# Small loads first, bias rows from a bf16 copy, and another order of the first loads in a transformer block on 8 cores

**Profile.** The page is one execution under the profiler, slowest core; times in us unless marked ns, Lnnn a source line. Parts: engine busy times, 40 slices in busy tenths (PEclk is TensorE's granted clock), DMA queues, the critical chain, the costliest instruction groups (busy, mean ns, idle before and its releaser), DMA issues.

```text
span 1358.5 us, 20199 instructions; the slowest of 8 cores (1353.1 to 1358.5 us)
## 1 busy us (share of the span) xinstructions
PE 1252.3 (92%) x6826; PEld 588.7 (43%) x6826; DVE 627.5 (46%) x849; ACT 649.8 (48%) x924; POOL 200.4 (15%) x174
## 2 busy tenths in 40 slices
PE   0599798999999999998899999979999999999997
PEld 0344344445454553332344444434444444444445
DVE  0549665655565333444322223653443443443457
ACT  0258788889889417777322223853003103202343
POOL 3000355310045001000342320010000000000000
PEclk9889899999999999999899999999999999999999
DMA  9993756130283206020462333383223205000015
GB/s 170 213 122 55 136 135 125 48 63 1 32 119 83 33 0 55 1 28 34 97 76 28 32 59 93 94 118 69 31 26 68 31 1 92 3 1 1 1 62 187
DMA packets 97507, 89.12 MB, mean 66 GB/s; under 512 B 37200, under 2 KB 83072, under 8 KB 97280
## 3 DMA queue, kind: packets, MB, share of 16 engines
q0 software_dynamic: 72640, 51.03, 28.3%
q1 hardware_dynamic: 24768, 36.81, 8.5%
HBM read 127.02 MB, written 8.41 MB: 100 GB/s over the span
## 4 chain that ended last, share of the span: by engine, by line
PE 85%; DVE 5%; ACT 4%; issue 4%; DMA 2%; SPq 1%; DVEq 0%; ACTq 0%; POOL 0%; POOLq 0%
PE psb L468 85%; ACT arena L473 3%; DVE arena L477 2%; DVE arena L496 1%; DMA arena<-sinks 1%; DVE arena L1045 1%; SPq L276 1%; DVE psb L477 0%; DMA scr<-arena 0%; DVE arena L500 0%; ACT L473 0%; DVE arena L486 0%; DVEq L315 0%; ACTq L315 0%; POOL arena L477 0%
## 5 line engine op out<-in xcount | busy, mean ns | idle before, releaser
L468 PE MATMUL psb<-arena 128*128 128x512 bf16 (+7 forms) x6826 | 1252.3, 347 | 98.4 <-ACT arena L473 52.8
L468 PEld LDWEIGHTS psb<-arena 128*128 128x128 bf16 (+3 forms) x6826 | 588.7, 101 | 761.8 <-issue 216.0
L473 ACT ACTIVATE arena<-psb 128x1024 bf16<-128x1024 f32 (+5 forms) x595 | 434.2, 787 | 413.9 <-PE psb L468 411.0
L477 DVE TENSOR_TENSOR arena<-psb,arena 128x512 f32<-128x512 f32 (+2 forms) x222 | 145.1, 660 | 276.3 <-ACT arena L473 181.4
L477 DVE TENSOR_TENSOR arena<-arena 128x512 bf16<-128x512 f32 (+3 forms) x150 | 111.1, 742 | 159.8 <-ACT arena L473 159.3
L496 DVE SCALAR_TENSOR_TENSOR arena<-psb,arena 128x512 f32<-128x512 f32 (+1 forms) x168 | 121.8, 725 | 136.0 <-PE psb L468 135.8
L473 ACT ACTIVATE arena<-arena 128x512 f32<-128x512 f32 (+4 forms) x211 | 139.3, 675 | 89.0 <-DVE arena L496 63.8
L473 ACT ACTIVATE arena<-psb,arena 128x512 f32<-128x512 f32 (+2 forms) x113 | 79.9, 709 | 156.9 <-PE psb L468 143.2
L500 DVE CAST arena<-psb 64x512 bf16<-64x512 f32 (+1 forms) x134 | 92.1, 688 | 86.2 <-PE psb L468 84.9
L477 POOL TENSOR_TENSOR arena<-arena 128x512 bf16<-128x512 f32 (+1 forms) x56 | 96.9, 1730 | 229.3 <-DVE arena L477 113.0
L1045 DVE RECIPROCAL arena<-psb 64x512 f32<-64x512 f32 x20 | 67.1, 3355 | 26.5 <-PE psb L468 25.9
(11 more groups left out here) (14 smaller groups left out, 32.9 us busy)
## 6 DMA issues: line engine op xcount, KB each, us to landing
arena<-w_ff POOLq DMA_DIRECT2D x16, 1024.0 KB, 10.9
arena<-ada_w POOLq DMA_DIRECT2D x12, 1024.0 KB, 15.1
arena<-xo SPq DMA_DIRECT2D x16, 512.0 KB, 4.8
arena<-xo SPq DMA_DIRECT2D x4, 2048.0 KB, 8.1
out<-arena SPq DMA_DIRECT2D x12, 512.0 KB, 3.0
arena<-xo POOLq DMA_DIRECT2D x4, 1024.0 KB, 29.5
arena<-xs POOLq DMA_DIRECT2D x4, 1024.0 KB, 31.9
arena<-xs SPq DMA_DIRECT2D x8, 512.0 KB, 4.4
```

Source lines behind the costliest of these rows:

```text
L468: S.op("pe", lambda e: e.matmul(out, lhsT=lhsT, rhs=rhs, start=start, stop=stop), reads=R, writes=Wr, sig=sig, cost=cost_of("pe", out, lhsT))
L473: S.op("act", lambda e: e.activation(out=out, in_=in_, func=func, **kw), reads=R, writes=Wr, cost=cost_of("act", out))
L477: S.op(eng, lambda e: e.tensor_tensor(out=out, in0=in0, in1=in1, op=op), reads=R, writes=Wr, cost=cost_of(eng, out, in0, in1))
```

**Timings so far.**

| | before |
|---|---|
| median time of 3 runs | 1360.99 us (the lowest 1359.23) |
| the profiled execution's own time | 1360.09 us |
| its span on the slowest core (core 5) | 1358.5 us |
| spans of the 8 cores | 1353.1 to 1358.5 us |
| granted TensorE clock, mean of each core | 0.981 to 0.984 |
| PE / DVE / ACT / POOL busy | 92% / 46% / 48% / 15% |
| share of PE in the chain that ended last | 85% |
| busy tenths of PE in the first six of 40 slices (34 us each) | 0 5 9 9 7 9 |
| PE busy in 58 to 80 us, and granted clock there | 17.91 us, 0.57 |

**Reference program.**

```python
# per sequence: x (4096, 1024), c (1024,); B = 4
mod = silu(c) @ ada_w + ada_b                      # (B, 6*1024)
sh1, sc1, ga1, sh2, sc2, ga2 = split(mod, 6)
h = rmsnorm(x, g1) * (1 + sc1) + sh1
proj = h @ w_in                                    # latents, SWA q/k/v, gates
y_mla = mla_attention(q_lat, kv_lat, k_rope, ...)  # 8 heads, causal
y_swa = swa_attention(q_s, k_s, v_s, sinks, rel_bias)
# swa: softmax over [scores + bias, sink], the sink column is dropped after it
merged = sigmoid(gl_a) * (y_mla @ w_o_mla) + sigmoid(gl_b) * (y_swa @ w_o_swa)
x = x + ga1 * (merged @ w_o)
h = rmsnorm(x, g2) * (1 + sc2) + sh2
x = x + ga2 * (square(relu(h @ w_ff1)) @ w_ff2)
return rmsnorm(x, gf)
```

**Change tried.** Five edits. The small loads of `hv`, `relT`, `eoh` and the sinks are recorded ahead of the load of the projection weights `wkvxf`. The exponential of the sinks on ScalarE now names `bvk` as something it reads, so that it comes after the bias rows. The bias rows are computed from `wkvb`, a bf16 copy of the weights that ScalarE makes in two halves, times `sh1s`, which is `sh1` split into a bf16 part and the rest of it (two columns, added by a `reduce_sum`), where they were float32 matmuls of one column. The loads of x groups 0 and 1 both come ahead of pieces 0 and 1 of `ada_w`, where group 1 came behind them. The output staging `ost` takes the memory of `h2` in place of a buffer of its own.

```diff
--- before.py
+++ after.py
@@ -553,20 +553,21 @@
         S.dma("sp", adab, adab_d, "c1", writes=["adab"])
         S.dma("sp", gains, gains_d, "c2", writes=["gains"])
 
-        def kc_src(w, c0, c1):
-            return w.rearrange("(kc p) n -> p kc n", p=128)[:, :, c0:c1]
-
-        KVC = 192
-        QC = 256
-        o_wf = A.alloc(8 * (KVC + QC) * 4, 0, 0, "wkvxf")
-        wkvxf = V(o_wf, F32, 8 * (KVC + QC), [8, KVC + QC])
-        S.dma("sp", wkvxf, kc_src(win_d, 0, QC + KVC), "wkvx", writes=["wkvxf"])
         S.dma("sp", hv, hv_d, "c4", writes=["hv"])
         S.dma("sp", relT[0:32, :], relT_d, "c5", writes=["relT"])
         S.dma("sp", eoh[0:32, :], eoh_d, "c6", writes=["eoh"])
         for gg in range(2):
             S.dma("sp", esink[64 * gg:64 * gg + 64, :], sinks_d[:, 8 * gg:8 * gg + 8].partition_broadcast(64), "c8",
                   writes=["esink"], group=True)
+
+        def kc_src(w, c0, c1):
+            return w.rearrange("(kc p) n -> p kc n", p=128)[:, :, c0:c1]
+
+        KVC = 192
+        QC = 256
+        o_wf = A.alloc(8 * (KVC + QC) * 4, 0, 0, "wkvxf")
+        wkvxf = V(o_wf, F32, 8 * (KVC + QC), [8, KVC + QC])
+        S.dma("sp", wkvxf, kc_src(win_d, 0, QC + KVC), "wkvx", writes=["wkvxf"])
 
         o_ada0 = A.alloc(4 * 8192, 0, 0, "ada0")
         ada0 = [V(o_ada0 + i * 8192, BF16, 8 * 512, [8, 512]) for i in range(4)]
@@ -589,10 +590,11 @@
             S.dma("pool", xbs[i % NXB], src.rearrange("(kc p) n -> p kc n", p=128)[:, :, 512 * g:512 * g + 512],
                   ("xst", i % NXB), writes=[("xst", i % NXB)])
 
-        x_load(0)
+        for i in range(2):
+            x_load(i)
         for i in (0, 1):
             ada0_load(i)
-        for i in range(1, NXB):
+        for i in range(2, NXB):
             x_load(i)
         S.dma("pool", ident_bf, ident_d, "c9", writes=["ident"])
         o_mask = A.alloc(3 * 128 * 2, 0, 3.5, "masks")
@@ -663,17 +665,27 @@
         MODS = [("mod", i) for i in range(4)]
         stt(gm1, modT[:, 8:16], 1.0, g1T, ALU.add, ALU.mult, [("mod", 2), ("mod", 3), "gains"], ["gm1"])
         bvk = cons(F32, 4)
+        sh1s = cons(BF16, 16, [8, 2])
+        o_wb = A.alloc(8 * (KVC + QC) * 2, 0, 0, "wkvb")
+        wkvb = V(o_wb, BF16, 8 * (KVC + QC), [8, KVC + QC])
+        for q in range(2):
+            act(wkvb[:, 4 * q:4 * q + 4, :], wkvxf[:, 4 * q:4 * q + 4, :], AF.Copy, ["wkvxf"], [("wkvb", q)])
+        cp("dve", sh1s[:, :, 0], sh1, [("mod", 0), ("mod", 1)], [("sh1s", 0)])
+        tt("dve", sh1s[:, :, 1], sh1, sh1s[:, :, 0], ALU.subtract, [("mod", 0), ("mod", 1), ("sh1s", 0)], [("sh1s", 1)])
         blk_of = ((0, 0, 128), (1, 128, 128), (2, 256, 128), (3, 384, 64))
         for (col, c0, M) in blk_of:
             for kc in range(8):
-                mm(PS(6)[0:M, col:col + 1], wkvxf[:, kc, c0:c0 + M], sh1[:, kc:kc + 1], kc == 0, kc == 7,
-                   ["wkvxf", ("mod", 0), ("mod", 1)], [("ps", 6)])
-            cp("dve", bvk[0:M, col:col + 1], PS(6)[0:M, col:col + 1], [("ps", 6)], ["bvk"])
+                mm(PS(6)[0:M, 2 * col:2 * col + 2], wkvb[:, kc, c0:c0 + M], sh1s[:, kc, :], kc == 0, kc == 7,
+                   [("wkvb", kc // 4), ("sh1s", 0), ("sh1s", 1)], [("ps", 6)], sig=(kc == 7 and col == 3))
+        for (c0, c1, M) in ((0, 3, 128), (3, 4, 64)):
+            S.op("dve", lambda e, c0=c0, c1=c1, M=M: e.reduce_sum(
+                out=bvk[0:M, c0:c1], in_=PS(6)[0:M, 2 * c0:2 * c1].rearrange("p (a b) -> p a b", b=2),
+                axis=mybir.AxisListType.X), reads=[("ps", 6)], writes=["bvk"], cost=0.2)
         mm(PS(6)[0:16, 0:128], relT[0:32, :], eoh[0:32, :], True, True, ["relT", "eoh", "bvk"], [("ps", 6)])
         memset("pool", wtab[0:16, :], NEG * 8.0, ["wtab"])
         act(wtab[0:16, 127:255], PS(6)[0:16, 0:128], AF.Copy, [("ps", 6)], ["wtab"], scale=8.0)
         S.dma("sp", scr_d, wtab[0:16, :], "c11", reads=["wtab"], writes=["scr"])
-        act(esink, esink, AF.Exp, ["esink"], ["esink"])
+        act(esink, esink, AF.Exp, ["esink", "bvk"], ["esink"])
         o_wx = A.alloc(8 * (KVC + QC) * 2, 0, 1, "wx")
         wx = V(o_wx, BF16, 8 * (KVC + QC), [8, KVC + QC])
         for kc in range(8):
@@ -1418,7 +1430,9 @@
         u = V(o_u, BF16, 8 * T, [8, T])
         it = 0
         it2 = 0
-        o_ost = A.alloc(2 * 8 * 512 * 4, 9, 9, "ost")
+        o_ost = o_h2
+        if S.live:
+            S.region(o_ost, 2 * 8 * 512 * 4, ["ost"])
 
         def final_apply(q, kcs=range(8)):
             c0, w = segs[q]
```

More of the change, by code:

```diff
@@ L554, in build_program @@
         S.dma("sp", gains, gains_d, "c2", writes=["gains"])
+        S.dma("sp", hv, hv_d, "c4", writes=["hv"])
+        S.dma("sp", relT[0:32, :], relT_d, "c5", writes=["relT"])
+        S.dma("sp", eoh[0:32, :], eoh_d, "c6", writes=["eoh"])
+        for gg in range(2):
+            S.dma("sp", esink[64 * gg:64 * gg + 64, :], sinks_d[:, 8 * gg:8 * gg + 8].partition_broadcast(64), "c8",
+                  writes=["esink"], group=True)
         def kc_src(w, c0, c1):
@@ L563, in build_program @@
         S.dma("sp", wkvxf, kc_src(win_d, 0, QC + KVC), "wkvx", writes=["wkvxf"])
[L564 to L569, removed]
         o_ada0 = A.alloc(4 * 8192, 0, 0, "ada0")
```

**Estimate beforehand.** The prediction took TensorE's waits in the first 100 us, fed by one load queue, as the bound. Earlier start 9 us plus bias rows 13 us, less 7 us, made 15 us: 1346 us, 8 times in 10 between 1334 and 1357.

**After the run.** Change in run time: -0.69%.

The kernel after takes 1349.90 and 1350.38 us in two runs; two others, in which cores ran at a mean granted clock of 0.81 to 0.93, are left out, as such runs are of every comparison. Its ratio to the kernel before is 0.9931, 95% interval 0.9907 to 0.9955. Of about 1360 us that is 9.4 us. The span of the profiled execution goes from 1358.5 to 1348.3 us.

A forecast was written before the change was run, and what follows sets the result against it.

The forecast's parts named there:

- the main term: First 100 us, TensorE: the float32 bias block, about 15 us at half clock, becomes about 1.5 us in bf16; 13 us out.
- The earlier start: Start of the kernel: without the sink-load wait, the first projection starts near 35 to 38 us instead of 46; about 9 us.
- The delay of pieces 0 and 1: Load queue of `ada_w` and x groups: pieces 0 and 1 land some 10 us later, so bias rows wait until about 60 us.
- The deduction of 7 us: Same queue feeds every x group: late bias rows, and groups 2 and 3 still landing at 70 to 78 us, cost 7 us.
- the two terms: First 100 us: earlier first projection, about 9 us, and shorter bias block, 13 us; together 22 us, not fully additive.
- The way to the other side: New scheduler order or buffer overlaps make ScalarE or VectorE wait for late pieces 0 and 1; all given back, 1364 us.
- the staging buffer: Output staging, now in the memory of `h2`: claimed to lie under no wait; no gain or loss counted.
- ScalarE's copies: Copies on ScalarE in the first stage, some 3 us: claimed to fall into its idle time.

**Why the prediction was right, and where its sum was off.**

The prediction forecast 15 us less (1346 us, range 1334 to 1357); 9.4 us less were measured (0.9931, 0.9907 to 0.9955). The direction and the range held, and the main term was the right one, but the sum was too large by over half of what was measured.

**The main cause is the bias rows.** In float32 they were four blocks of matmuls with copies between them, 61.80 to 75.96 us on the slowest core, at half of TensorE's full clock, and TensorE's in-order queue and every group's tail stood behind them. With the bf16 bias rows alone on the kernel before, the kernel took 1350.7 us, ratio 0.9930, all that the whole change gave; with float32 rows put back into the changed kernel it took 1356.8 us, ratio 0.9981. The prediction had 13 us for this term, from four groups of 3.54 us; the fourth, of half the width, took 1.84 us. Alone the term is worth 9.5 us: the 32 matmuls did shrink to 1.29 us (1.5 were estimated), but the rows were ready only 10.6 us sooner: the block shrank from 14.2 to 1.8 us, sums included, and it started 1.7 us later (64.1 against 62.3 us, means of eight cores), behind more VectorE work of group 0 and the split of the shift in two parts. Beside the other edits it is worth 6.8 us, which the intervals do not tell from 9.5.

**The earlier start was the term that failed.** TensorE's first matmul had waited for the load of the sinks, and the prediction took 9 us for the end of that wait: first projection at 35 to 38 us instead of 46. That start came (34.0 us), and was hardly worth anything: with the sink exponential moved behind the bias rows and nothing else changed, the first projection started at 36 us and the kernel gained 2.4 us (0.9982, 0.9970 to 0.9994). An earlier start of TensorE does not make loads land sooner. Two things ate most of it. TensorE reached the matmuls of pieces 0 and 1 of `ada_w` before these had landed, 50.82 and 57.44 us. And the earlier modulation released 1.5 MB of `wukv` and `wuq` on the other queue at 38 us instead of 55, so that piece 1 landed at 57.2 us instead of 49.0 on the same core. With these loads held back it landed at 52.2 us, and the gain rose from 2.4 to 5.4 us. Twelve on-chip copies of 128 KB on that queue also began 17 us sooner, held back or not; whether they are the rest of the delay stays open. The prediction reckoned landings from one queue alone. That the small loads now come first was not timed by itself; the move of the sink exponential alone gave the earlier start.

**The delay of pieces 0 and 1 by the new load order was seen, and was there.** Group 1 now loads ahead of them; the prediction put the delay at 10 us and the rows at "about 60 us". Piece 1 landed at 63.1 us, and the rows were ready at 74.4, since the list scheduler put group 1's projection between. With the old load order put back alone the kernel took 1346.9 us, ratio 0.9903: the new order costs 2 to 4 us, about as much as the earlier start brought. That the late rows themselves cost this is not shown: with an output staging buffer of its own, the changed kernel had them ready at 66.7 us and took 1351.0 us, no less.

**The deduction of 7 us had the right idea and half the size.** It was taken because one queue feeds all x groups, so that later groups land no sooner. Groups 2 and 3 landed at 69.4 and 76.4 us, as forecast (70 to 78), and group 4 shows the limit best. Its load is issued when group 0's projection frees a buffer. The issues of that load, count, KB and us to landing, in the kernel before (issued at 56.24 us) and after (at 43.43 us):

```profile
arena<-xo POOLq DMA_DIRECT2D x1, 1024.0 KB, 27.2
```

```profile
arena<-xo POOLq DMA_DIRECT2D x1, 1024.0 KB, 41.8
```

It lands at 83.4 us before and at 85.2 us after: issued 12.8 us sooner, it lands no sooner. Of the 22 us of the two terms, 12.6 did not come; 7 had been taken off.

**The rest.** The way to the other side, a new order that gives all back at 1364 us, did not come: with another placement of the staging buffer, hence another order with group 1 projected 18 us sooner, the time was 1351.0 us. ScalarE's copies lay under no wait, as forecast: they took 3.3 us from 29.27 us, and the first projection waited for x group 0, at 34.04 us. Nor did the staging buffer: 1351.0 us with one of its own is within 1 us of the kernel after.

The Trainium skill, page "DMA: Bandwidth & Descriptors", section "Queues, rings and completion order", says that each DMA engine takes turns, packet by packet, between the queues that have work. By that rule a load on SyncE's queue slows those already waiting on GpSimd's, and the trace agrees: piece 1 came 8.2 us later with `wukv`, `wuq` and the twelve copies 17 us sooner on the other queue, and 5.0 us of it came back when `wukv` and `wuq`, 1.5 MB, were held.

**What to carry to other kernels.**

When a stage is fed by one queue that is always behind, first list when each load lands, and ask of every wait you remove which landing comes next; an earlier start is worth only the distance to that landing, and may release other loads in front of it. Float32 matmuls with one column are worth a look where later work stands behind them in an engine's queue: here 14.2 us of them became 1.8. An edit of a load order should be timed by itself: here it took back what another edit of the same change had won.

**What the runs showed of the hardware.**

A float32 matmul of 128x128 by one column costs two records of 0.22 us (3.54 us for 16 records, 8 matmuls) at a granted clock of 0.50, which is the lower of TensorE's two levels (1.2 of 2.4 GHz). The bf16 one costs 0.031 us (0.99 us for 32) at that clock as at full clock, and with two columns 0.040 at 0.50 (1.29 us for 32). At 0.50 one float32 term is thus 14 times a bf16 one.

The time of a float32 group does change with the clock. The columns of the next rows are the window, its length, busy time and count of PE, PEld, DVE, ACT and POOL, then the granted clock, the DMA share and GB/s. The first two rows are the first two float32 groups of the changed kernel with float32 rows put back (core 3), the next two the bf16 one-column matmuls of two pieces of `ada_w` in the kernel after (core 7):

```profile
65.29:67.40 2.11, 2.11 (x16) 2.02 (x16) 0.00 (x0) 0.00 (x0) 0.00 (x0) 0.87 1.20 172
67.81:71.35 3.54, 3.54 (x16) 3.45 (x16) 0.00 (x0) 1.04 (x1) 0.00 (x0) 0.50 1.14 153
```

```profile
26.71:27.80 1.09, 0.99 (x32) 0.93 (x32) 0.82 (x1) 0.00 (x0) 0.00 (x0) 1.00 1.24 210
57.00:58.05 1.05, 0.99 (x32) 0.94 (x32) 0.00 (x0) 0.00 (x0) 0.00 (x0) 0.50 1.19 174
```

The same 16 float32 records took 2.11 us at a mean clock of 0.87 and 3.54 us at 0.50; time multiplied by clock is 1.8 us in both. So part of the price of the float32 block, and of the gain of its removal, is the clock that it ran at; every one of its groups in the kernel before ran at 0.50.

The same columns for longer stretches: 60 to 80 us with only the sink exponential moved, which holds most of the float32 block, and 46 to 60 us in the kernel after:

```profile
60.00:80.00 20.00, 18.63 (x81) 13.70 (x81) 3.51 (x7) 3.96 (x5) 0.27 (x1) 0.54 1.16 157
```

```profile
46.00:60.00 14.00, 4.08 (x40) 1.86 (x40) 0.45 (x2) 2.62 (x4) 0.00 (x0) 0.55 1.11 242
```

TensorE is busy for 18.6 of 20 us in the first row and for 4.1 of 14 in the second, and both are granted about half of the full clock. The Trainium skill, page "TensorE: Matmul & The Clock Gate", section "Weight-path perf modes — Fast Weight Load (FWL) and DoubleRow", says that the fast weight load is not used for FP32; the trace agrees as far as it goes, with 3.49 us for 16 float32 weight loads (0.22 us each) and 0.94 us for 32 in bf16 (0.03 us each), both at a granted clock of 0.50.
